# Order of the value copy, the gate-weight splits and two early weight loads in a hybrid streaming encoder layer stack

### Which function is being tuned?

```
h = rmsnorm(x, g_pre) * (1 + scale) + shift
q, k, v, gates = split(h @ w_in)
# retention, per head, blocks of frames
o = einsum(einsum(q, k) * decay, v) + einsum(q * q_dec, S);  S = c_dec * S + einsum(k * k_dec, v)
# mLSTM: the same with exponential gates and a normaliser; GLA: with a decay per k channel
o = head_rmsnorm(o) * g_head * silu(z)
x = x + gate * rmsnorm(o @ w_out, g_post)
```

### Which lines change?

1. At t = 0 of every head ScalarE ran tanh of the gates (in C also the copy of the next head's decay) and then copied v. Now it copies v first, then (in C) takes the decay and its exponential, then runs tanh, as for the other tiles.
2. The six value and gate tiles of A are split after q/k copies 0, 2, 4, 5, 6, 7 in place of 0, 2, 2, 4, 4, 6. In C the last gate tile is split after copy 2 in place of copy 1, and VectorE's part of it comes behind the product that makes k ready.
3. Value tiles 0 and 1 of the first head of B and of C are loaded at the end of the phase in front, beside the two q/k tiles, and no longer at the start of their own phase. `act_split` of the phase in front, and that phase's end, wait for all four.

```diff
-FIRST_TILES = {"retention": ("w_in_even", (4 * D, 4 * D + P)), "gla": ("w_in_odd", (0, 512)),
+FIRST_TILES = {"retention": ("w_in_even", (4 * D, 4 * D + P, 6 * D, 6 * D + P)), "gla": ("w_in_odd", (0, 512, D, D + P)),
...
-    def start(self, sp):
-        for i in range(len(self.at)):
+    def start(self, sp, a=0, b=4):
+        for i in range(a, min(b, len(self.at))):
             sp.dma_start(self.place[:, i], self.w[:, :, self.at[i]:self.at[i] + self.n]).then_inc(self.loaded.sem, 16)
...
-        after = {"A": (0, 2, 2, 4, 4, 6), "B": (0, 2, 4, 6), "C": (-1, -1, 0, 1)}[kind]
+        after = {"A": (0, 2, 4, 5, 6, 7), "B": (0, 2, 4, 6), "C": (-1, -1, 0, 2)}[kind]
...
-                    for c in range(early):
-                        load_v(h, c)
                     for ct in range(2, CT):
...
-                    for ct in range(2):
-                        sp.sem_inc(wql[ct].sem, 16)
+                    for i in range(2):
+                        sp.sem_inc(wql[i].sem, 16)
+                        sp.sem_inc(wvl[i].sem, 16)
...
-                        if t == 0:
-                            tanh_gates()
-                            if kind == "C" and ahead is not None:
-                                take_decay(ahead)
                         act.wait_ge(*v_psum.done(h, t))
                         act.wait_ge(*state_psum.before(h, t))
                         act.activation((v_sample if t == PT else v)[0:R, 0:DV], PS[3][P - R if t == PT else 0:P, 0:DV], ACT.Copy
                                        ).then_inc(v_half.sem if t == PT else v_copied.sem, 1)
+                        if kind == "C" and ahead is not None and t == 0:
+                            take_decay(ahead)
                         if kind == "C" and ahead is not None and t in (0, 1):
                             (decay_exp, decay_log)[t](ahead)
-                        if t:
-                            tanh_gates()
+                        tanh_gates()
...
                         low_v(dve, h, 2)
                         dve.tensor_tensor(qk[:, 0, 0:TOK], raw[:, 0, :], lb[:], ALU.mult)
-                        low_v(dve, h, 3)
                         dve.wait_ge(*qk_copied.done(h, NP - 1))
                         dve.tensor_tensor(qk[:, 1, 0:TOK], raw[:, 1, :], lc[:], ALU.mult).then_inc(qk_ready.sem, 1)
+                        low_v(dve, h, 3)
...
                     if NORM and pos == 2:
-                        first.start(sp)
+                        first.start(sp, 0, 2)
+                if NORM:
+                    first.start(sp, 2, 4)
```

### What did one profiled run look like?

The page is one execution under the profiler, slowest core; times in us unless marked ns, Lnnn a source line. Parts: engine busy times, 40 slices in busy tenths (PEclk is TensorE's granted clock), DMA queues, the critical chain, the costliest instruction groups (busy, mean ns, idle before and its releaser), DMA issues. The chain is left out here.

```text
span 1630.7 us, 30733 instructions
## 1 busy us (share of the span) xinstructions
PE 1520.0 (93%) x11056; PEld 1419.0 (87%) x11056; DVE 979.9 (60%) x2122; ACT 625.5 (38%) x1491; POOL 181.0 (11%) x384
## 2 busy tenths in 40 slices
PE   6999999999899999799799999999999999977898
PEld 2689898888899999799698999898999999966898
DVE  2676565655667767643555654576677667753522
ACT  2522222322232322332554442355555465543521
POOL 1000000000000000000100010023122212312000
PEclk9999999999999999899899999999999999988999
DMA  9434333340732533123361322321211111020223
GB/s 331 117 101 111 90 97 103 91 109 16 160 115 74 161 90 109 48 96 88 104 121 49 79 56 69 86 57 45 58 53 50 52 43 55 5 73 2 90 88 117
DMA packets 195260, 141.01 MB, mean 86 GB/s; under 512 B 18332, under 2 KB 178584, under 8 KB 194916
## 3 DMA queue, kind: packets, MB, share of 16 engines
q1 hardware_dynamic: 177772, 130.22, 28.6%
q10 hardware_dynamic: 17400, 9.60, 2.2%
HBM read 128.65 MB, written 11.15 MB: 86 GB/s over the span
## 5 line engine op out<-in xcount | busy, mean ns | idle before, releaser
L182 PE MATMUL bank<-hT,w_high 128*128 128x288 f32 x1152 | 362.1, 314 | 15.0 <-ACT retention_qkT_raw L1273 6.9
L184 PE MATMUL bank<-hT,w_high 128*128 128x288 f32 x1152 | 343.0, 298 | 0.0
L183 PE MATMUL bank<-hT,w_low 128*128 128x288 f32 x1152 | 342.8, 298 | 0.0
L182 PEld LDWEIGHTS bank<-hT,w_high 128*128 128x128 f32 x1152 | 220.6, 191 | 17.4 <-ACT gT L1273 6.8
L183 PEld LDWEIGHTS bank<-hT,w_low 128*128 128x128 f32 x1152 | 220.7, 192 | 0.0
L184 PEld LDWEIGHTS bank<-hT,w_high 128*128 128x128 f32 x1152 | 219.7, 191 | 0.0
L182 PE MATMUL bank<-output_w_split,gT_high 128*128 128x256 f32 x512 | 143.7, 281 | 0.0
L184 PE MATMUL bank<-output_w_split,gT_high 128*128 128x256 f32 x512 | 143.4, 280 | 0.0
L183 PE MATMUL bank<-output_w_split,gT_low 128*128 128x256 f32 x512 | 142.7, 279 | 0.0
L183 PEld LDWEIGHTS bank<-output_w_split,gT_low 128*128 128x128 f32 x512 | 96.8, 189 | 0.0
L182 PEld LDWEIGHTS bank<-output_w_split,gT_high 128*128 128x128 f32 x512 | 96.1, 188 | 0.1
(11 more groups left out here) (491 smaller groups left out, 3591.0 us busy)
## 6 DMA issues: line engine op xcount, KB each, us to landing
x<-in_w_in_even SPq DMA_DIRECT2D x72, 512.0 KB, 5.2
x<-in_w_in_odd SPq DMA_DIRECT2D x56, 512.0 KB, 4.7
x<-in_w_ada SPq DMA_DIRECT2D x32, 256.0 KB, 4.5
front_w_ada<-in_w_ada SPq DMA_DIRECT2D x6, 1024.0 KB, 13.9
output_w_raw<-in_w_out_even SPq DMA_DIRECT2D x12, 512.0 KB, 3.5
output_w_raw<-in_w_out_odd SPq DMA_DIRECT2D x12, 512.0 KB, 3.5
gdn_E<-G_rows SPq DMA_DIRECT2D x8, 576.0 KB, 5.1
gT<-in_w_ada SPq DMA_DIRECT2D x16, 256.0 KB, 3.3
```

The source lines that it names most:

```text
L182: pe.matmul(out, w[0], x[1], start=first, stop=False)
L183: pe.matmul(out, w[1], x[0], start=False, stop=False)
L184: return pe.matmul(out, w[0], x[0], start=False, stop=last)
```

### What were the times without the change?

| what | value |
|---|---|
| median of 3 runs | 1629.49 us (1626.28 to 1629.89) |
| the profiled execution's own time | 1632.42 us |
| span of the profile | 1630.7 us, mean granted TensorE clock 0.974 |
| TensorE matmul busy | 1520.0 us, 93% |
| VectorE busy | 979.9 us, 60% |
| ScalarE busy | 625.5 us, 38% |
| GpSimd busy | 181.0 us, 11% |
| weight tiles of 512 KB from w_in_even, median issue to landing | 5.2 us (72 loads) |

### What did the forecast say?

TensorE, 93% busy, was taken as the bound, so only its waits count: 3.5 + 5 + 1 + 5 + 4.5 + 1 = 20 us, less 2 us, from 1629.49 us gives 1611.5 us, between 1603 and 1621.

### What happened to the run time?

New time over old: 0.9889, so faster.

| | before | changed |
|---|---|---|
| median time | 1627.88 us | 1609.68 us |
| ratio to before | | 0.9889, 95% interval 0.9875 to 0.9904 |
| the profiled execution's own time | 1632.42 us | 1610.02 us |
| span of the profile | 1630.7 us | 1608.2 us |
| mean granted TensorE clock | 0.974 | 0.973 |

The kernel is 18.2 us faster by the medians (four runs of each; 1629.49 us, from which the forecast was counted, is the median of three of the same four runs of before). The two spans differ by 22.5 us, because the profiled execution of before lies 4.5 us above its median; a part read from the two traces can therefore be a few us larger than its share of the 18.2 us.

A forecast was written before the change was run, and what follows sets the result against it.

The forecast's parts named there:

- The value copy: At t = 0 in mLSTM, GLA and retention: copying v before tanh removes TensorE waits, 3.5, 5 and perhaps 1 us.
- where 5 were counted: GLA heads: waits under "issue", 5.8 us in five places, hide the numerator matmul waiting for the copy of v; 5 us gained.
- the late scores: mLSTM head 0: scores come late as well, so 3.5 us was counted of the 5.2 us wait in four heads.
- The mLSTM splits: mLSTM q/k copies: splitting later frees ScalarE from a weight load; of 6.1 us waits in three heads, 5 us counted.
- a late last gate tile: mLSTM: the last gate tile may now arrive a little late, so 5 us was counted against 6.1 us of waits.
- a late last tile as the way to lose: mLSTM gate projections: gate tiles split last delay each some 6 us in four heads, 24 us lost; chance of slower 0.02.
- The early loads: Starts of retention and GLA: value tiles loaded earlier gain 4.5 us and about 1 us.
- the start of retention: First value tile, waited for 8.45 us, costs TensorE a 4.8 us wait; loading it earlier gains 4.5 us.
- the next limit: Start of retention: after the value tile the third q/k tile limits, but it is issued earlier too; 4.5 us still counted.
- The cost that the prediction feared: Phase end: four loads delay the split that waits for them all; named within the slower case, 1633.5 us, chance 0.02.
- GLA, where 1 us was counted: Start of GLA: the decay chain gains about 1 us.
- waits that move elsewhere: Whole kernel: 2 us taken off the 20 us sum because some waits only move.

### Why was the prediction right, and which of its terms were off?

The forecast was 1611.5 us, 18 us less than before; measured were 1609.68 us, 18.2 us less, ratio 0.9889. The main cause is the value copy at t = 0: with ScalarE's order alone changed, the kernel took 1619.01 against 1630.33 us, ratio 0.993, or 11.4 us. The moved mLSTM splits alone gave 4.4 us and the early loads alone 3.3 us. The three add up to 19.1 us against 18.1 us (0.0111 x 1627.88) for the whole; with intervals of 2 to 4 us on each side of these figures they agree, but an overlap of a few us isn't excluded. The sum came out right, but its terms did not all.

A fourth piece, GLA's last gate tile split one copy later, got no term in the sum and was not run alone. The four GLA heads are 7.5 us shorter in the changed kernel, and 6.9 + 1.6 us with the value copy alone and the early loads alone, so no gain of it is shown.

**The value copy: counted at 9.5 us, measured at 11.4 us (7.7 to 15.0 us).** The argument was that TensorE's numerator matmul needs both the gate projection and ScalarE's copy of v, and that the copy stood behind tanh, which itself waits for the gate projection. The measurement confirms it: the 5.2 us of waits on the mLSTM value copy vanished, and the 5.8 us that the profile called "issue" fell to 0.9 us. So those "issue" waits in GLA (5.5 us in four places) were waits on the value copy behind tanh and two decay copies; in GLA's first head the numerator matmul started 0.10 us after that copy ended. The term lies within the interval. By the traces the four GLA heads became 6.9 us shorter where 5 were counted, and more than the 4.9 us of "issue" waits that went; what the rest is stays open. In mLSTM head 0 the late scores took over with a wait of 1.6 us, as foreseen.

**The mLSTM splits: counted at 5 us, measured at 4.4 us (2.3 to 6.4 us), by two errors that cancel.** That the term came out right is luck. In heads 1 to 3 ScalarE had stood up to 6.2 us behind a weight load while a finished q/k projection waited to be copied. Split later, that was gone in all three heads, and their q/k phases shortened by 9.1 us, not by the 6.1 us of waits. Of the rest, about 1.7 us are matmuls of one head, which ran at a granted clock of 0.66 for 5 us behind the stall and at 1.00 without it; in the other two heads the clock stayed at 1.00, and 1.2 us stay open. Against that, the sum had only about 1 us for a late last gate tile. The loss was 5.2 us with the splits alone, all in head 0. There VectorE computes the gate rows between the splits; the fourth tile's split moved behind them, and the ring made the sixth tile's load wait for it. In the changed kernel TensorE stood 3.0 us and then ran a whole 5 us stretch at a clock of 0.50. With head 0 alone put back to its old places, the changed kernel took 1603.80 us, ratio 0.9841 to the kernel before, and its head 0 80.16 us in place of 85.14 us. The prediction had named a late last tile as the way to lose; it comes true where VectorE has other work between the splits, and in no other head.

**The early loads: counted at 5.5 us, measured at 3.3 us (1.5 to 5.2 us).** The prediction took 4.5 us for the start of retention, nearly the whole 4.8 us wait on the first value tile. The q/k tile behind it sets the next limit: it was issued at once at the start of the phase and still landed some 8 us later, so a wait of 3.3 us came in place of 4.8 us (over three traces each, 1.9 to 3.8 us in place of 4.8 to 6.4 us), and head 0 of retention gained 2.6 us. The cost that the prediction feared, that the phase end now waits for four loads, did not come: that part of the mLSTM phase took 62.64 against 62.65 us. GLA, where 1 us was counted, gained about 3 us between the end of retention's third head and DeltaNet.

The forecast took 2 us off its sum of 20 us for waits that move elsewhere; that this covered the misses is luck as well. What stays open is how the 7.8 us between the two ratios (of the changed kernel and of the one with head 0 put back) divide: 5.0 us lie in head 0 by the traces, and the rest is within the two intervals.

### What carries over to other kernels?

On an engine that works in order, put the copy that releases the busiest engine ahead of work that itself waits for a later result of that engine; a wait that the profile puts down to nothing can be this one, and the timeline of the other engine shows it. When splits or loads are moved in a ring, follow each slot through the engine that frees it, in the first iteration too, where one-time work may stand in between. Read a stall together with the granted clock of the matmuls behind it, head by head: here it fell behind one of three such stalls.

### What was not expected of the hardware?

Behind a stall of some 2 us in front of dense matmuls the granted clock fell in one execution and not in another of the same instructions. In mLSTM head 0, where the kernel before and the one with the early loads alone run the same code, TensorE waited 2.1 and 2.0 us for the value copy. Here are the stretches behind it, first before, then with the early loads:

```profile
100.00:105.00 5.00, 4.43 (x19) 4.18 (x20) 4.00 (x12) 1.25 (x5) 0.00 (x0) 0.66 0.18 67
```

```profile
100.00:105.00 5.00, 4.07 (x30) 3.94 (x31) 4.26 (x12) 1.61 (x6) 0.00 (x0) 1.00 0.22 81
```

The granted clock is 0.66 in one and 1.00 in the other, and the head took 82.20 and 80.63 us. Within one execution the same holds: in the kernel before the clock fell behind a stall of 2.6 us in mLSTM head 2 and stayed at 1.00 behind 2.0 and 1.5 us in heads 1 and 3. A stretch of one trace can thus differ by 1.6 us with no change in the program, which is why the parts were settled by timed runs.

The first loads of retention are slow, too: the tile of 512 KB issued first in that phase reached ScalarE 8.2 us (changed kernel, a q/k tile issued at 393.38, split at 401.62) and 9.5 us (before, a value tile, 403.52 and 413.02) later, while the median of all such loads from issue to landing is 5.3 and 5.2 us. Why is not shown.
